# The sum of squares of y: four tiles added on VectorE ahead of one product with ones

**Profiler page.** How to read it: one execution, slowest core, us unless ns; L and a number is a source line. 1 busy time by engine, 2 the same in 40 slices (tenths; PEclk the granted TensorE clock), 3 DMA queues, 4 the chain that set the end, 5 groups by cost and what they waited for, 6 DMA issues and landing times. The chain is left out here.

```text
span 1518.5 us, 27179 instructions
## 1 busy us (share of the span) xinstructions
PE 1435.1 (95%) x10645; PEld 1348.8 (89%) x10645; DVE 823.0 (54%) x1190; ACT 654.2 (43%) x1086; POOL 217.2 (14%) x398
## 2 busy tenths in 40 slices
PE   5998999999989999999999989979999999999997
PEld 4997777888889988989979978879999999999997
DVE  3554545888733666786777665655444444442221
ACT  4565445666622454654554553414432332322121
POOL 3001232000031223222122111121100000000001
PEclk9999999999999999999999979989999999999999
DMA  3235664222275433334334223272222222222331
GB/s 114 71 82 170 182 200 132 66 71 64 70 164 152 101 108 110 100 101 122 107 98 121 81 83 100 76 248 74 71 82 83 83 83 83 83 79 85 104 94 47
DMA packets 201109, 157.35 MB, mean 104 GB/s; under 512 B 13672, under 2 KB 187216, under 8 KB 200959
## 3 DMA queue, kind: packets, MB, share of 16 engines
q1 hardware_dynamic: 175394, 97.93, 22.5%
q0 software_dynamic: 25232, 57.70, 13.2%
q10 hardware_dynamic: 384, 0.37, 0.1%
HBM read 132.04 MB, written 23.91 MB: 103 GB/s over the span
## 5 line engine op out<-in xcount | busy, mean ns | idle before, releaser
L451 PE MATMUL tile_banks<-x_hi,w_hi 128*128 128x288 f32 (+1 forms) x1808 | 536.8, 311 | 15.2 <-ACT gate_out L1708 14.0
L452 PE MATMUL tile_banks<-x_lo,w_hi 128*128 128x288 f32 (+1 forms) x1808 | 511.7, 297 | 0.0
L455 PE MATMUL tile_banks<-x_hi,w_lo 128*128 128x288 f32 (+1 forms) x1808 | 389.0, 297 | 0.0
L451 PEld LDWEIGHTS tile_banks<-x_hi,w_hi 128*128 128x128 f32 (+1 forms) x1808 | 343.1, 190 | 29.8 <-issue 25.6
L452 PEld LDWEIGHTS tile_banks<-x_lo,w_hi 128*128 128x128 f32 (+1 forms) x1808 | 343.5, 190 | 4.8 <-issue 3.6
L425 DVE TENSOR_TENSOR w_lo<-w_raw,w_hi 128x1024 fp32r<-128x1024 f32 (+2 forms) x169 | 208.4, 1233 | 172.3 <-ACT w_hi L419 171.1
L455 PEld LDWEIGHTS tile_banks<-x_hi,w_lo 128*128 128x128 f32 (+1 forms) x1808 | 292.4, 189 | 0.4
L419 ACT ACTIVATE w_hi<-w_raw 128x1024 fp32r<-128x1024 f32 (+2 forms) x169 | 175.6, 1039 | 102.6 <-PE tile_banks L455 102.2
L452 PE MATMUL tile_banks<-f_lo,w_hi 128*128 128x288 f32 x352 | 98.4, 296 | 0.0
L451 PE MATMUL tile_banks<-f_hi,w_hi 128*128 128x288 f32 x352 | 98.3, 295 | 0.0
L455 PE MATMUL tile_banks<-f_hi,w_lo 128*128 128x288 f32 x352 | 74.0, 291 | 0.0
(11 more groups left out here) (367 smaller groups left out, 2515.5 us busy)
## 6 DMA issues: line engine op xcount, KB each, us to landing
w_raw<-in_w_in SPq DMA_DIRECT2D x68, 512.0 KB, 3.7
w_raw<-in_w_gate SPq DMA_DIRECT2D x22, 512.0 KB, 3.6
w_raw<-in_w_up SPq DMA_DIRECT2D x22, 512.0 KB, 3.7
k_page<-in_cache_k SPq DMA_DIRECT2D x64, 128.0 KB, 2.5
v_page<-in_cache_v POOLq DMA_DIRECT2D x64, 128.0 KB, 2.9
old<-in_state_ssm POOLq DMA_DIRECT2D x32, 256.0 KB, 3.5
out_ssm_sample<-old POOLq DMA_DIRECT2D x32, 256.0 KB, 2.8
w_raw<-in_w_pb SPq DMA_DIRECT2D x16, 512.0 KB, 3.4
```

What stands on the lines that cost most here:

```text
L451: nc.tensor.matmul(out, wh, xh[:, HALVES[h]], start=start and k == 0, stop=False, skip_group_check=onto)
L452: nc.tensor.matmul(out, wh, xl[:, HALVES[h]], start=False, stop=False, skip_group_check=onto)
L455: mm = nc.tensor.matmul(out, wl, xh[:, HALVES[h]], start=False, stop=stop and k == last, skip_group_check=onto)
```

**Timings so far.**

| | before |
|---|---|
| median of 3 runs | 1512.83 us |
| lowest, highest | 1505.63, 1516.34 us |
| profiled execution: its own time, span | 1519.96, 1518.5 us |
| TensorE matmul busy | 1435.1 us, 95% |
| VectorE busy | 823.0 us, 54% |
| ScalarE busy | 654.2 us, 43% |
| mean granted TensorE clock | 0.981 |

**Task.**

```python
y = y + p['d_skip'][:, None].astype(y.dtype) * xs
y = y.reshape(b, T, D_INNER) * jax.nn.silu(z)
y = rmsnorm(y.reshape(b, T, N_GROUPS, D_INNER // N_GROUPS),
            p['ssd_norm_w'].reshape(N_GROUPS, D_INNER // N_GROUPS)).reshape(b, T, D_INNER)

def rmsnorm(x, w):
    xf = x.astype(jnp.float32)
    y = xf * lax.rsqrt(jnp.mean(xf * xf, axis=-1, keepdims=True) + EPS) * w.astype(jnp.float32)
```

**Change tried.** The four squares go to four buffers of their own: the two of before, and the rooms of `y_rinv` and `y_root`. VectorE waits for all four, adds them to one tile in three additions, and TensorE makes one product with ones per half. On VectorE the step `slot(key)` is taken apart: `make_lo` stays ahead of the additions, `empty` comes after them. The semaphore `y_summed` now goes from VectorE to TensorE.

```diff
+        squares = [conv_acc[:, 0, 0:T], conv_acc[:, 1, 0:T], decay[:, 0:5, :].rearrange("p h l -> p (h l)")[:, 0:T], y_root]
...
 # TensorE
-                for j in range(PG):
-                    pe.wait_ge(sem("y_squared"), PG * g + j + 1)
-                    for h in range(2):
-                        key = ("y_ss", g, h)
-                        if j == 0:
-                            wait_read(pe, key)
-                        mm = pe.matmul(spare(key)[:, 0:HALF], ones[:, :], conv_acc[:, j % 2, HALVES[h]], start=j == 0, stop=j == PG - 1, skip_group_check=True)
-                        if j == PG - 1:
-                            mm.then_inc(bank_full[use[key][0]], 1)
-                    if j < 2:
-                        mm.then_inc(sem("y_summed"), 1)
+                pe.wait_ge(sem("y_summed"), g + 1)
+                for h in range(2):
+                    key = ("y_ss", g, h)
+                    wait_read(pe, key)
+                    pe.matmul(spare(key)[:, 0:HALF], ones[:, :], squares[0][:, HALVES[h]]).then_inc(bank_full[use[key][0]], 1)
...
 # ScalarE
                 for j in range(PG):
                     eng.wait_ge(sem("y_gated"), PG * g + j + 1)
-                    if j >= 2:
-                        eng.wait_ge(sem("y_summed"), 2 * g + j - 1)
-                    eng.activation(conv_acc[:, j % 2, 0:T], y_t[:, j, :], ACT.Square).then_inc(sem("y_squared"), 1)
+                    eng.activation(squares[j], y_t[:, j, :], ACT.Square).then_inc(sem("y_squared"), 1)
...
 # VectorE
                 for key in before:
-                    slot(key)
+                    make_lo(chunk_of[key] + 1)
+                eng.wait_ge(sem("y_squared"), PG * (g + 1))
+                eng.tensor_tensor(squares[2], squares[2], squares[3], ALU.add)
+                link(eng.tensor_tensor(squares[0], squares[0], squares[1], ALU.add))
+                eng.tensor_tensor(squares[0], squares[0], squares[2], ALU.add).then_inc(sem("y_summed"), 1)
+                for key in before:
+                    empty(key)
                 eng.wait_ge(sem("y_rooted"), g + 1)
```

**Predicted.** TensorE, busy 95% of the span, was taken to bound the kernel. Delays of 2.1, 1.7 and 1.7 us less 3.1 us saved give +2.4 us; clock loss makes it +5.4 us: 1518 us, range 1509 to 1526.

**Outcome.** The kernel now needs 0.54% more time.

| | before | changed |
|---|---|---|
| median | 1510.24 us (22 runs) | 1518.43 us (22 runs) |
| lowest, highest | 1499.77, 1527.44 us | 1505.17, 1534.0 us |
| span of the profiled execution | 1518.5 us | 1515.2 us |
| mean granted clock in it | 0.981 | 0.975 |

The ratio to the kernel before is 1.0054, with a 95% interval of 1.0028 to 1.0080: slower, by 4 to 12 us, which is less than 1%. The two profiled executions stand the other way round, 1518.5 and 1515.2 us, so single spans can't be subtracted here. What can be compared is a stretch between two instructions that both kernels have.

What follows compares the result with a forecast made beforehand.

Steps and rivals of the forecast that it cites:

- The saving: Last state-space group: the additions end before TensorE comes, so the fewer product records save 3.1 us.
- The delays at full clock: Ends of the first three groups: the product with ones ends 2.1, 1.7 and 1.7 us later.
- The forecast of the product itself: Group at 868 us: additions release the product at 873.2; it is done at 874.3 against 872.6.
- The clock was forecast to fall in the stand: Each new TensorE stand of 5 us probably lowers the clock, lengthening the short product by about 1 us, three times.
- The delay was forecast to pass to xdt: Root, scaling and next group's xdt hang on the product; TensorE already waits 1.91 us for xdt, so delay passes on.
- the forecast of +5.4 us: Whole kernel: +2.4 us at full clock, plus about 1 us of lower clock three times.
- The other side: All groups: VectorE's additions end ahead of TensorE, 12 us saved, time 1501 us; no separate chance given.

**Why the prediction was right, and which of its terms were off.**

**The main cause.** The product with ones is released 2.2 us later than the squares allow, because three additions on VectorE stand between. In three of the four groups TensorE is there first: it stood 13.8 us in sum where its matmuls had waited 0.2 us. The stretch from the state's transposes to the next group's xdt grew from 20.05, 20.06 and 20.06 us to 22.82, 22.16 and 22.36 us. With the additions taken out altogether (the sum then covers one tile of four) it was 19.97, 19.42 and 20.17 us. Removing 12 matmul records per group saved 3.07 us only in the last group, whose additions end 0.8 us before TensorE comes; the change made there alone showed it, 15.67 against 18.74 us.

**Point by point.** The saving was forecast at 3.1 us and only for the last group: 3.07 us. The delays at full clock were forecast at 2.1, 1.7 and 1.7 us. With TensorE kept busy through that wait by eight useless products, so that the clock stayed at 1.00, they measured 1.80, 1.25 and 1.25 us: 4.3 us in place of 5.5. The forecast of the product itself was good: in the third group its end came 12.49 us behind the start of the state's transposes, where 12.53 was reckoned. What it had wrong is the path behind. It counted from the end of one product to the end of the other, but what follows is ScalarE's logarithm, which starts on the first half of the result. ScalarE's rows of that group in the kernel before, then with the wait filled:

```profile
871.36 1.28 ACT L1960 ACT_TABLE_LOAD   x1
872.65 0.89 ACT L1964 ACTIVATE old_t<-spare_bank,eps_col 128x288 f32<-128x288 f32 x2
```

```profile
872.97 1.28 ACT L1957 ACT_TABLE_LOAD   x1
876.05 0.98 ACT L1961 ACTIVATE old_t<-spare_bank,eps_col 128x288 f32<-128x288 f32 x2 [1.80 <-PE spare_bank L1432]
```

In the kernel before, ScalarE's own load of a function table, behind the fourth square, ended at 872.64 and the logarithm started right behind it, when the whole product was done (872.63). In the other kernel the table was there long before, and the logarithm started at 876.05, 0.45 us ahead of the product's end at 876.50. So the logarithm came only 1.16 us later, counted from the state's transposes, where 1.7 was reckoned. In the first group it came 1.70 us later, where 2.1 was reckoned.

The clock was forecast to fall in the stand, TensorE's wait ahead of the product, and to stretch the short product by 1 us in each of three groups. It did: the four records took 2.1 to 2.3 us in place of 1.24 us, and filling the wait gave back 0.97, 0.85 and 1.05 us. The Trainium skill, page "TensorE: Matmul & The Clock Gate", section "HAM oscillation — how this bites in real kernels", describes waits between short runs of matmuls after which the array comes back at half rate. This trace agrees, with a granted clock of 0.50 and a stand of 4.4 us. It is not certain for shorter ones: after stands of 2.2 us with the additions removed, the product took 1.24 us in one group and 2.29 us in the next.

The delay was forecast to pass to xdt, with the slower tiles hidden in the wait for it: that wait shrank from 5.4 to 1.9 us over the three groups, so it did hide them.

So the forecast of +5.4 us stands against +4.1 us in the four stretches, and nearly all of the difference is the delay at full clock, sized 1.2 us too long. The time itself rose by 8.2 us (4.2 to 12.1), which holds 5.4.

**Luck in the number.** 1518 us was forecast and 1518.43 measured, but the forecast started from 1512.83 us, the median of three runs. The 22 runs of the kernel before give 1510.24 us. A rise of 5.4 us was forecast and 8.2 us measured, and that the two times meet so closely is chance.

**What stays open** is whether the time lost more than the stretches show, and where. All kernels against the one before, in us; the last two columns are shares of the full clock. The last says by how much the low clock in the first three stretches alone lowers the mean of its one trace, against none in the kernel before:

| | four stretches | time, by the ratio (95%) | mean clock over the runs | lost in the first three stretches |
|---|---|---|---|---|
| changed | +4.1 | +8.2 (4.2 to 12.1) | | 0.0044 |
| changed, timed again | +4.7 | +6.6 (2.0 to 11.2) | -0.0071 | 0.0044 |
| wait filled with eight useless products | +1.2 | +1.7 (-3.0 to 6.4) | +0.0010 | 0 |
| change in the last group only | -3.1 | -0.2 (-5.6 to 5.3) | -0.0012 | 0 |
| change in the other three groups only | +8.1 | +7.4 (2.3 to 12.6) | -0.0041 | 0.0046 |
| no additions | -3.7 | +1.2 (-2.6 to 4.8) | -0.0026 | 0.0023 |
| additions behind the release | +1.4 | -4.1 (-8.8 to 0.8) | -0.0030 | 0.0056 |

The first timing and the kernel without additions point to some microseconds lost elsewhere; the kernel with the additions behind the release points the other way, at a lower mean clock than the kernel before. Among 35 runs of the kernel before, 0.001 less of mean clock goes with 1.3 us more time. For the changed kernel, 0.0027 of the 0.0071 lies outside the three stretches, which would be 3.5 us by that slope, an estimate from one trace. So the clock is of a size to carry a loss elsewhere, but no run shows that it does. The long stretches at half clock that differ from trace to trace are in the kernel before too. In four traces, that of the kernel before among them, one set in within 4 us behind a wait of TensorE for the load of `old`, an input state, and lasted about 10 us or more. The rows of the kernel before, the wait and then a window with the granted clock:

```profile
895.20 1.09 PE L1361 MATMUL spare_bank<-ident,old 128*128 128x128 f32 x4 [1.86 <-DMA old<-in_state_ssm]
```

```profile
897.00:900.00 3.00, 3.00 (x17) 3.00 (x15) 0.19 (x1) 1.22 (x1) 0.00 (x0) 0.50 0.62 173
```

In the changed kernel, run again, it came behind such a wait of 2.40 us, but two others, of 2.05 and 2.06 us, were not followed by one, and some came without such a wait. Whether the change makes these waits longer or more frequent, no run shows.

**The other side** of the forecast, 12 us saved because the additions end ahead of TensorE everywhere, was true of one group in four.

VectorE's additions took 0.75 to 0.76 us each. The Trainium skill, page "VectorE: DVE Perf Modes", section "The TRN2 errata — SBUF-src ops pay a fixed extra latency per instruction", gives (N + 151) / 0.96 ns for an fp32 addition of two tensors. For N = 576 that is an estimate of 757 ns, and the trace agrees. The two additions that don't depend on each other start 0.68 us apart, and the third, which waits for the second, 0.79 us behind it.

**What to carry to other kernels.**

Here, moving a sum from the busiest engine to an idle one paid only where the idle engine finished before the busy one arrived. Ask that for each occurrence: one group of four gained 3.07 us and three lost 2.1 to 2.8 us. An accumulation on TensorE that starts with the first operand overlaps with the making of the others; a chain of additions starts behind the last. Look also at what stands behind the new work on its engine: with the release put first, the emptying of two tiles came late and TensorE waited 2.1 us for banks instead. And count a delay at the start of the next reader: here the logarithm came 1.16 us later where the product's end came 1.6 us later.

**What the runs showed of the hardware.**

Eight useless products, 4.04 us of work put where TensorE stood 4.4 to 4.9 us, made that place faster: 21.31 against 22.16 and 22.36 us, as the granted clock stayed at 1.00 (2.4 GHz) and did not fall to 0.50 (1.2 GHz). The granted clock can fall while TensorE does nothing at all: in a window of 2 us without any matmul it was 0.62. The time of a run goes with its mean granted clock: 35 runs of one kernel on one core lie between 1501.63 and 1528.12 us, with a correlation of -0.88 between the two (-0.83 without the two longest). But a lower mean clock is not always lost time: with the additions behind the release it was 0.0030 lower than before, and the time was no longer. The intervals from 12 runs were 0.5 to 0.7% wide, 7 to 11 us, so a difference of 3 us has to be read from stretches of the trace.
